# Fox attention: the largest scores over the partitions by GpSimd's partition_all_reduce instead of TensorE transposes and VectorE row maxima

### What is the reference?

```python
def fox_layer(x, g_in, w_in, b_f, w_out):
    h = rms_norm(x, g_in)
    q, k, v, f_logit, gate = split_cols(h @ w_in, ODD_SPLITS)
    log_cum = jnp.cumsum(jax.nn.log_sigmoid(f_logit + b_f), axis=1)
    # per head: s = q k^T / 8 + log_cum[t] - log_cum[s], causal mask,
    #           p = softmax(s) over the keys, o = p v
    o = causal_block_attention(q, k, v, log_cum=log_cum)
    return x + (o * jax.nn.silu(gate)) @ w_out
```

### What does the change do?

For each of the two heads of a step, one GpSimd instruction reads MR[h] and writes the maximum over the 128 partitions to all partitions of a new SBUF tile ML[h]. The move subtracts ML[h] instead of adding the negated maximum from PSUM. The turning of the values waits for other events than before, since the two PSUM banks that it shares are no longer used for the maxima. On GpSimd the two new instructions stand between the preparation of the next weights and the sums; on TensorE the quads 2 to 6 now follow each other directly.

```diff
--- before.py
+++ after.py
@@ -1579,13 +1579,13 @@
         LEFT = [[tiled(e, 4) for e in s3] for s3 in LEFT]
         RIGHT = [tiled(WR[3][:, 0:2048], 4), tiled(WR[3][:, 2048:4096], 4), tiled(A[:, X0:X0 + 2048], 4)]
         MR = [scr(40 + 2 * h, 512) for h in range(2)]
+        ML = [scr(58, 512), XB[2][:, 512:1024]]
         SU = [scr(44 + 2 * h, 512) for h in range(2)]
         RC, MKT = scr(48, 512), scr(50, 512)
         GX = [scr(52 + 2 * n, 512) for n in range(2)]
         LC, NLC = scr(24, 1024), scr(28, 1024)
         NLK = tiled(XB[2][:, 0:128], 8)
         ONEF = XB[2][:, 128:192]
-        MX = XB[2][:, 192:200]
         bfc = stats(1)
         d_wf, d_bf = d_xt[3].again(), d_xt[4].again()
         wf_zero = event("gate_weights_zeroed")
@@ -1596,7 +1596,7 @@
         last_sums, tanh_done = p_turned.again(), pt_a.again()
         quad_made, quad_a, quad_v = lat_proj.again(7 * 15), lat_sq.again(15), lat_eps.again(7 * 15)
         left_made, right_made = lat_root.again(15), lat_normed.again(4)
-        kmax_done, kmax_turned, m_known, m_spread = (e.again() for e in (sw_max, sw_turned, sw_added, ws_done))
+        kmax_done, m_spread = (e.again() for e in (sw_max, ws_done))
         st_moved, st_exp, st_sum, st_pv, st_out = (e.again() for e in (pt_v, sw_exp, sw_out, pv_done, og_done))
         vt_turned, vt_a = q_turned.again(), qt_a.again()
         gates_done = sw_gr.again()
@@ -1903,34 +1903,14 @@
             m.then_inc((ring_made if u < 15 else last_sums).sem, 1)
 
         def pe_fox_turn_values(p):
-            P.wait_ge(st_moved, fox_chunks_before(2 * p + 1))
+            P.wait_ge(lc_out, 1)
+            P.wait_ge(vt_a, 2 * p)
             P.wait_ge(quad_v, 14 * p + 6)
             for half in range(2):
                 for j in range(4):
                     t = 4 * half + j
                     m = tr(bank(4 + half)[:, 128 * j:128 * j + 128], VT[:, 128 * t:128 * t + 128])
                 m.then_inc(vt_turned.sem, 1)
-
-        def pe_fox_turn_largest(u):
-
-            for h in range(2):
-                P.wait_ge(kmax_done, 2 * u + h + 1)
-                if u:
-                    P.wait_ge(st_moved, fox_chunks_before(u - 1, h) + len(fox_chunks(u - 1)))
-                else:
-                    P.wait_ge(lc_out, 1)
-                P.wait_ge(vt_a, 2 * ((u + 1) // 2) - 1 + h)
-                for j in range(4):
-                    m = tr(bank(4 + h)[:, 128 * j:128 * j + 128], MR[h][:, 128 * j:128 * j + 128])
-                m.then_inc(kmax_turned.sem, 1)
-
-        def pe_fox_spread_largest(u):
-
-            for h in range(2):
-                P.wait_ge(m_known, 2 * u + h + 1)
-                for j in range(4):
-                    m = tr(bank(4 + h)[:, 128 * j:128 * j + 128], MX[:, 4 * h + j:4 * h + j + 1].to_broadcast([128, 128]))
-                m.then_inc(m_spread.sem, 1)
 
         def pe_fox():
             meet(P, out1_over)
@@ -1960,19 +1940,13 @@
                 if u:
                     pe_fox_values(u - 1)
                     pe_fox_sums(u - 1, fox_free(("d", u - 1)))
-                pe_fox_turn_largest(u)
                 if quad:
-                    pe_quad(u, 2)
-                    pe_quad(u, 3)
-                else:
-                    pe_fox_out_ahead(1, 1)
-                pe_fox_spread_largest(u)
-                if quad:
-                    for j in range(4, 7):
+                    for j in range(2, 7):
                         pe_quad(u, j)
                     if u % 2:
                         pe_quad(u + 1, 0)
                 else:
+                    pe_fox_out_ahead(1, 1)
                     pe_fox_out_ahead(0, 1)
                     pe_fox_out_ahead(0, 0)
             P.wait_ge(quad_v, 7 * QUADS)
@@ -2104,8 +2078,8 @@
             V.wait_ge(m_spread, 2 * u + h + 1)
             for b, n, lo in fox_chunks(u):
                 w = sx(g, h, b, lo, n)
-                vec.tensor_tensor(w, w, tiled(bank(4 + h)[:, lo:512], 1).to_broadcast([128, n, 512 - lo]),
-                                  ADD).then_inc(st_moved.sem, 1)
+                vec.tensor_tensor(w, w, tiled(ML[h][:, lo:512], 1).to_broadcast([128, n, 512 - lo]),
+                                  SUB).then_inc(st_moved.sem, 1)
 
         def dve_fox_out(u):
 
@@ -2160,10 +2134,6 @@
                         dve_fox_gate(u // 2, n)
                 if u:
                     dve_fox_out(u - 1)
-                for h in range(2):
-                    V.wait_ge(kmax_turned, 2 * u + h + 1)
-                    vec.tensor_reduce(MX[:, 4 * h:4 * h + 4], tiled(bank(4 + h), 4), AXX, MAX,
-                                      negate=True).then_inc(m_known.sem, 1)
                 if u < QUADS:
                     dve_quad(u, 2)
                     dve_quad(u, 3)
@@ -2189,6 +2159,11 @@
                 g = u % 2
                 if u + 1 < QUADS:
                     pool_left(u + 1)
+                for h in range(2):
+                    G.wait_ge(kmax_done, 2 * u + h + 1)
+                    if u:
+                        G.wait_ge(st_moved, fox_chunks_before(u - 1, h) + len(fox_chunks(u - 1)))
+                    pool.partition_all_reduce(ML[h], MR[h], 128, bass.bass_isa.ReduceOp.max).then_inc(m_spread.sem, 1)
                 for h in range(2):
                     for i, (b, n, lo) in enumerate(fox_chunks(u)):
                         G.wait_ge(st_exp, fox_chunks_before(u, h) + i + 1)
```

### What does the profiler show before the change?

The page is one execution under the profiler, slowest core; times in us unless marked ns, Lnnn a source line. Parts: engine busy times, 40 slices in busy tenths (PEclk is TensorE's granted clock), DMA queues, the critical chain, the costliest instruction groups (busy, mean ns, idle before and its releaser), DMA issues.

```text
span 2377.0 us, 26007 instructions
## 1 busy us (share of the span) xinstructions
PE 2293.3 (96%) x9753; PEld 1335.1 (56%) x9753; DVE 1268.5 (53%) x2617; ACT 580.5 (24%) x1341; POOL 654.2 (28%) x533
## 2 busy tenths in 40 slices
PE   8899999999999999999999999999999999969996
PEld 4676657664444444444444566774464464457884
DVE  4544424454477787776764546667541144652217
ACT  2344433331122222212121211112110031111115
POOL 1000000025435445345346000001752105512215
PEclk9999999999999999999999999999999999979998
DMA  7000210032011101011025310111343012287976
GB/s 239 1 1 1 89 36 1 1 108 98 24 29 36 31 23 36 18 36 36 18 89 168 111 36 14 45 36 40 129 170 123 0 71 99 99 294 233 313 241 264
DMA packets 134973, 204.38 MB, mean 86 GB/s; under 512 B 17480, under 2 KB 75720, under 8 KB 134840
## 3 DMA queue, kind: packets, MB, share of 16 engines
q1 hardware_dynamic: 127208, 183.61, 23.1%
q0 software_dynamic: 6768, 18.80, 2.9%
q10 hardware_dynamic: 864, 0.22, 0.0%
HBM read 172.26 MB, written 36.19 MB: 88 GB/s over the span
## 4 chain that ended last, share of the span: by engine, by line
PE 88%; DVE 4%; POOL 3%; DMA 2%; issue 2%; ACT 1%; SPq 0%; POOLq 0%; ACTq 0%; DVEq 0%
PE banks L172 82%; PE banks L175 6%; DMA arena<-x_scratch 1%; POOL arena L1474 1%; POOL arena L1492 0%; DVE arena L931 0%; POOL arena L1469 0%; POOL arena L260 0%; POOL arena L1475 0%; POOL out_dram L3679 0%; POOL arena L1477 0%; DMA x_scratch<-arena,slots 0%; DVE arena L2075 0%; DVE arena L470 0%; DMA out_dram<-arena 0%
## 5 line engine op out<-in xcount | busy, mean ns | idle before, releaser
L172 PE MATMUL banks<-arena 128*128 128x512 f32 (+13 forms) x8203 | 2148.2, 451 | 39.2 <-DVE arena L483 10.5
L172 PEld LDWEIGHTS banks<-arena 128*128 128x128 f32 (+4 forms) x8203 | 1174.4, 182 | 919.3 <-issue 829.4
L175 PE MATMUL banks<-arena 128*128 128x128 f32 (+2 forms) x1456 | 206.2, 277 | 23.4 <-DMA arena<-x_scratch,slots 6.4
L175 PEld LDWEIGHTS banks<-arena 128*128 128x128 f32 (+2 forms) x1456 | 166.4, 140 | 89.2 <-issue 65.7
L260 POOL TENSOR_TENSOR arena<-arena 128x1 f32<-128x1 f32 (+1 forms) x93 | 78.4, 843 | 454.9 <-DVE arena L2741 311.8
L2205 POOL TENSOR_TENSOR arena<-arena 128x512 f32<-128x512 f32 (+3 forms) x160 | 154.4, 967 | 166.0 <-ACT arena L2016 146.4
L1469 POOL TENSOR_TENSOR arena<-arena 128x512 f32<-128x512 f32 x4 | 9.3, 2320 | 574.6 <-PE banks L175 455.1
L2016 ACT ACTIVATE arena<-arena 128x512 f32<-128x512 f32 (+4 forms) x160 | 81.6, 576 | 314.4 <-DVE arena L2107 313.3
L2075 DVE TENSOR_TENSOR arena<-arena 128x512 f32<-128x512 f32 (+3 forms) x160 | 105.1, 714 | 28.4 <-ACT arena L2008 28.3
L2107 DVE TENSOR_TENSOR arena<-arena,banks 128x512 f32<-128x512 f32 (+4 forms) x160 | 89.6, 625 | 1.1 <-PE banks L175 1.1
L2059 DVE SCALAR_TENSOR_TENSOR arena<-banks,arena 128x512 f32<-128x512 f32 (+3 forms) x128 | 61.4, 540 | 36.5 <-PE banks L172 36.5
(11 more groups left out here) (348 smaller groups left out, 1769.2 us busy)
## 6 DMA issues: line engine op xcount, KB each, us to landing
arena<-in_w_gate_up_dram SPq DMA_DIRECT2D x17, 2048.0 KB, 10.9
x_scratch<-arena SPq DMA_DIRECT2D x40, 512.0 KB, 2.9
arena<-in_w_down_dram SPq DMA_DIRECT2D x17, 1024.0 KB, 12.2
arena<-in_o_w_in_dram SPq DMA_DIRECT2D x32, 512.0 KB, 5.4
arena<-x_scratch SPq DMA_DIRECT2D x32, 512.0 KB, 6.1
arena<-in_x_dram SPq DMA_DIRECT2D x16, 512.0 KB, 7.1
arena<-in_w_in_dram SPq DMA_DIRECT2D x16, 512.0 KB, 7.2
arena<-in_w_xkv_dram SPq DMA_DIRECT2D x4, 2048.0 KB, 11.7
```

Source lines behind the costliest of these rows:

```text
L172: return pe.matmul(o, a, b, start=start, stop=stop)
L175: return pe.transpose(o, a, ident)
```

### How long did it take before?

| | us |
|---|---|
| time, median of 3 runs | 2379.09 |
| span of the profiled execution | 2377.0 |
| TensorE matmuls busy | 2293.3 (96%) |
| VectorE busy | 1268.5 (53%) |
| ScalarE busy | 580.5 (24%) |
| GpSimd busy | 654.2 (28%) |
| chain of waits that ended last: TensorE | 88% |

### What happened to the run time?

Slower: a run takes 1.4% more time than it did.

The changed kernel took 2420.0 us (median of 4 runs, 2385.5 to 2421.1) against 2379.0 us before: a ratio of 1.0137, 95% interval 1.0077 to 1.0198, so slower by 41 us: clear of noise, and less than 2%. The wide interval is part of the finding: one of the four runs took 2385.5 us.

The account below looks back on a forecast made before the run. TensorE was taken to bound the stage, saving 34 us (2345 us without waiting), but waiting for two GpSimd reductions makes a step 43 us instead of 36.05, 111 us more over 16 steps: 2490 us, range 2346 to 2950.

Parts of the forecast that it names:

- What TensorE saves: On TensorE, two groups of eight transposes removed per step, 1.09 and 1.04 us: about 2.1 us a step, 34 us in all.
- I take T = 10: On GpSimd, the estimated duration in us of each of two serial reductions per step, from a range of 7 to 11.
- the step becomes 2T + 23 = 43 us: Per step, two reductions plus 23 us not overlapping them, instead of 36.05 us: 7 us more, times 16 is 111 us.
- Seven passes: On GpSimd, halving over 128 partitions at 0.98 to 1.56 us a pass, giving 7 to 11 us for one reduction.
- needs under 6 us: On GpSimd, a quick library reduction has results ready before VectorE's moves; TensorE keeps its 34 us: 2347 us, chance one in three.
- The 23 us that "cannot overlap": On VectorE, 21.6 us from second move to next maxima plus the move's 1.7 us, claimed unable to overlap both reductions.
- the break-even at T = 6.5 us: The reduction time at which the change would neither gain nor lose, T being the duration of each GpSimd reduction.
- GpSimd's load: GpSimd's three groups of elementwise work, about 18 us a step, allowing about T = 6.5 us before GpSimd becomes the limit.
- The rival: On GpSimd, each reduction needs under 6 us, so VectorE's moves do not wait: 2347 us, chance one in three.

### Why was the prediction right in direction and wrong in size and cause?

The change replaced TensorE's transposes and VectorE's row maxima by a GpSimd reduction over the partitions. I forecast 2490 us, 111 us slower; measured were 2420.0 us, 41 us slower. The loss that I forecast did not come, and another that I had not thought of did; that the direction was right is luck.

**What TensorE saves: nearly right.** I counted 34 us for 256 transposes from the lengths of their groups. Pipelined, a group of eight held the next matmul back by 0.93 and 0.88 us: 29 us in all.

**The failed step: "I take T = 10" and "the step becomes 2T + 23 = 43 us".** T was the time of one reduction, and the sum let VectorE and TensorE wait for two of them in every step. One reduction of 128x512 takes 1.9 us. Seven passes at an elementwise instruction's price is no measure for a library instruction. In an odd step both results were there 4.3 us before VectorE reached the move, and over the whole stage the moves waited 1.0 us for reductions in the trace of the execution of 2421 us. The wait on which the sum was built did not come. By my own rule ("needs under 6 us") the kernel should then have taken 2347 us. The rest of the sum is weak as well. The 23 us that "cannot overlap" are what VectorE took in a step that TensorE limited, which is no lower bound. And the break-even at T = 6.5 us was no safe limit: with each reduction done twice, 3.6 to 3.7 us a head, moves did wait for reductions, because a pair of them starts only some 6 us after GpSimd's last addition. GpSimd's load, put at 18 us a step, was 14.6 us in the kernel before (188.9 us busy in 466 us).

**The main cause, which the prediction left out.** The "moves" are VectorE's subtractions of the maximum from the scores, and the change took their second operand from PSUM to SBUF. With both operands in SBUF they collide with GpSimd's additions for the denominator, which read SBUF too. In the odd steps (second half of the queries) the six moves of a head went from 3.93 us to 7.18 and 7.72 us, VectorE's drain of a TensorE product behind them came some 7 us late, TensorE stood idle 48.6 us more, and its matmuls took 22.8 us more. Against the 29 us saved that is 42.4 us, and the spans differ by 42.8 us. Four runs show it. The kernel before, with only this operand copied to SBUF, took 2446.0 us, 67 us more, with no new GpSimd work. The changed kernel with the operand copied back to PSUM took 2361.8 us. With most of GpSimd's sums of the odd steps left out it took 2355.0 us. With one wait more, so that the sums start after the moves, it took 2382.9 us; the changed kernel run beside it took 2407.8 us.

The Trainium skill, page "SBUF — State Buffer", section "Who interferes with whom", states this for such a pair: "A DVE instruction with two SBUF inputs contends with a GpSimd instruction that reads SBUF". Its section "SBUF: two separate sides" adds that whichever of the two starts first holds the shared ports for its whole instruction, while the other is fully blocked. The traces agree: a 128x128 move rose from 278 ns to 1350 ns, about the length of one GpSimd add (1.27 us at 128x512 in the kernel before). Where the moves went first, an add rose to 4.21 us instead. With most of GpSimd's sums left out the same moves kept 3.96 us. Had I read the diff for where each operand lies, this collision was foreseeable, though not its size.

**The clock is part of it.** After TensorE's wait of 4.62 us the granted clock of the next 5 us was 0.59, where the same stage before had 1.00 throughout; full speed is 2.4 GHz, so that stretch ran mostly at the 1.2 GHz level. The longer matmuls go with these waits: 22.8 us here, 21.6 us with only the operand moved, 3.2 us with it moved back. An estimate of the clock's part: in stretches of 5 us from 640 to 1320 us, TensorE's busy time times what the granted clock lacked of full speed adds up to 16.1 us in the changed kernel and to 0.0 in the kernel before. By this about 16 of the 22.8 us are the clock; the rest was not separated.

**The rival had some truth.** With each reduction done twice the kernel took 2413.3 us, and its moves waited 35.9 us for reductions: lateness costs too, at another place. It is also why the kernel with the additional wait keeps nothing of the 29 us: in it the moves waited 25.0 us for reductions. The changed kernel itself has this in its quicker executions: in the one of 2397.9 us the moves waited 11.9 us, where GpSimd had been held up by the moves and began its next reductions late. The kernel with the operand back in PSUM keeps 17 us: TensorE was idle 7.8 us more than before and its matmuls took 3.2 us more. Of its idle time before matmuls in this stage, 9.3 us, 6.4 us were waits for the drain of quad 2 (the third of TensorE's seven products of a step), which stands behind the reciprocal on VectorE; that TensorE comes to it earlier now, without the transposes in between, fits this but was not tested.

### What carries over to other kernels?

When a change moves a result from PSUM to SBUF, look at who reads it next: a VectorE instruction that now has two SBUF operands can be held up by GpSimd instructions that read SBUF beside it, and can hold them up (shown here for its two-input additions and for the reduction). Put the operand back through an engine with time (ScalarE's two copies of 0.6 us a step turned 41 us lost into 17 us gained), or order the two engines' work apart. And an in-order engine off the critical path becomes critical when it drains the banks of the bottleneck: here 7 us late in nearly every second step.

### What did the runs show that I had not expected?

**GpSimd pays a gap at each change between the reduction and two-input additions.** Where its input was ready, the reduction started 5.4 to 6.4 us after the end of the last addition in all kernels that have it, and the next addition never came sooner than 6.6 us after the reduction; a copy in between started within 0.53 us where its input was ready, and the gap then came behind it (in the kernel with the additional wait: copy 0.53 us after the reduction, next addition 7.85 us after the copy). So a pair of reductions of 3.6 us occupies GpSimd for some 16 us. The Trainium skill, page "GPSIMD Engine Reference", section "Instruction dispatch", gives about 6 us for loading code at the first call to a freshly loaded kernel; here a gap of that size recurs in every step, in both directions. The changed kernel's trace has two MODIFY_POOL_CONFIG instructions ahead of every pair of reductions and two ahead of the first addition behind it, 64 in all in 16 steps; the kernel before has none in this stage. Their duration (min/median/max ns), first and last start:

```profile
L2180 POOLq MODIFY_POOL_CONFIG  x32: 6/47/88, 673.0 to 1248.1; - x32
...
L2166 POOLq MODIFY_POOL_CONFIG  x32: 6/10/15, 662.4 to 1235.1; - x32
```

The first of each kind stand 5.7 us before the reduction at 668.07 us and 6.8 us before the addition at 679.83 us. That fits a load of code at every change, but no run took it away, so it is not shown.

**A reduction holds up a move too.** In the kernel with the additional wait, the first head's four moves of an even step begin at 961.66 us beside the second head's reduction (961.54 to 963.41 us) and take 2.56 us; the second head's four, from 965.34 us on, take 1.68. This costs less than 1 us in a step.

**One program has two courses.** In the same execution, two steps took 72.0 us and later 77.9 us, by which of GpSimd's additions and VectorE's moves was held up. At the turn the additions started 0.13 us before the moves; in the pair before it, 0.89 us after them. What locks a course in is open.
